# Five waits between and inside the stages of a two-layer RWKV, attention and expert kernel are rearranged

### What is the reference?

```python
# modulation: one row for the context, one for the latent tokens
m = silu(cvec) @ ada_w + ada_b
h = rmsnorm(y, norm_mix) * (1 + scale) + shift
# layer 0
dx = centred_shift(h) - h                  # 0.5 * (left + right neighbour) - h
xr, xw, xk, xv, xa, xg = [h + dx * mu[n] for n in range(6)]
r, k, v = xr @ w_r, xk @ w_k, xv @ w_v     # and small projections, then the scan
# layer 1
q, k, v = split(h @ w_qkv, 3)              # k and v of the context are outputs
# each layer, after the mixer
y = y + gate2 * hier_moe(modulate(y, norm_ffn, shift2, scale2))
# end
y_out = y * rsqrt(mean(y * y) + eps) * final_norm
```

### Which lines change?

Five things change. The modulation becomes part of the projections' block, and shifts, neighbour sums and mixes wait for single chunks. The store of the new values is awaited by the stage after the attention instead of in its own. The sixth side piece, and in layer 1 the broadcast gain of the last norm behind it, are issued after the first gather has landed. The last norm takes its sums of squares from transposed rows on ScalarE instead of by matmuls with a column of means. In the other expert stage the squares go to the mean matmuls unpaired.

```diff
-def phase_ada(k):
+def ada_stage(k):                # same work, as functions for one block with the projections
...
-            norm.shift_act(act, (0, 1, 2))
...
-            norm.shift_on(dve, nc.vector, (5, 6, 7), norm.moved_dve)
+        norm.shift_on(dve, nc.vector, (6, 7), norm.moved_dve)
...
 def phase_rwkv_project(k):
...
-            add_sides(0, 4)
-            dve.wait_ge(step, 6)
+            ada_vector(dve)
             for i, mu in enumerate(MU):
                 for c in range(DC):
+                    if i == 0 and c == 0:
+                        dve.wait_ge(norm.moved, 5)
+                        add_sides(0, 2)
+                        dve.wait_ge(step, 6)
+                    if i == 0 and c == 2:
+                        norm.shift_on(dve, nc.vector, (5,), norm.moved_dve)
+                        dve.wait_ge(norm.moved, 7)
+                        dve.wait_ge(norm.moved_pool, 2)
+                        add_sides(2, 4)
+                        dve.wait_ge(step, 12)
                     if i == 0 and c == 4:
+                        dve.wait_ge(norm.moved_pool, 4)
+                        dve.wait_ge(norm.moved_dve, 6)
                         add_sides(4, DC)
-                        dve.wait_ge(step, 12)
+                        dve.wait_ge(step, 18)
...
+            ada_sync(sp)
             for n in range(first + NS - 2, first + NS):
-                load_piece(k, sp, n, n)
+                load_piece(k, sp, n, first - DC)
...
-            prepare(0)
+            ada_scalar(act)
+            norm.shift_act(act, (0, 1))
+            act.wait_ge(norm.moved, 5)
+            prepare(0, 0, 2)
+            norm.shift_act(act, (2,))
+            act.wait_ge(norm.moved, 7)
+            prepare(0, 2, 3)
+            act.wait_ge(norm.moved_pool, 4)
+            prepare(0, 3, 5)
+            act.wait_ge(norm.moved_dve, 6)
+            prepare(0, 5, DC)
...
-            router.store(sp)     # in both expert stages; it issued the sixth side piece
...
 def expert_stage(k, router, layer, x_slab, name, v_gain, mod_at):
...
-        pe.wait_ge(x_added, 4)
-        for i in range(2):
-            pe.wait_ge(paired, i + 1)
-            norm.mean_of(i, squares[:, 2 * i, :])
-        for c in range(4, DC):
-            pe.wait_ge(norm.squared, c + 1)
-            norm.mean_of(c, squares[:, c, :])
         if mod_at is not None:
+            for c in range(DC):
+                pe.wait_ge(norm.squared, c + 1)
+                norm.mean_of(c, squares[:, c, :])
             norm.broadcast(pe)
         else:
+            for j, (bank, lo, hi) in enumerate(turned_parts):      # chunks 0-3, 4-6, 7
+                pe.wait_ge(x_added, 2 * hi)
+                for n in range(NT):
+                    for c in range(lo, hi):
+                        last = nc.tensor.transpose(turned_x(j, n)[:, P * (c - lo):P * (c - lo) + P], x[:, c, P * n:P * n + P], k.ident[:])
+                    last.then_inc(x_turned, 1)
             pe.wait_ge(x_gained, 4)
             for n in range(NT):
-                for g in range(2):
-                    for c in range(4 * g, 4 * g + 4):
-                        last = nc.tensor.transpose(k.psum[:, 1 + 3 * g + n, P * (c % 4):P * (c % 4) + P],
-                                                   (x if g else gained)[:, c, P * n:P * n + P], k.ident[:])
-                    last.then_inc(out_turned, 1)
+                pe.wait_ge(part_ok, n + 1)
+                for c in range(4):
+                    last = nc.tensor.transpose(turned_x(0, n)[:, P * c:P * c + P], gained[:, c, P * n:P * n + P], k.ident[:])
+                last.then_inc(gained_turned, 1)

     def sync(sp):
+        sp.wait_ge(gathered0, 16)
+        load_side(k, sp, layer, range(5, 6))
         if mod_at is None:
             sp.dma_start(gain_row, a["final_norm"].partition_broadcast(P)).then_inc(gain_in, 16)
...
-            pool.wait_ge(norm.squared, 2 * i + 2)
-            nc.gpsimd.tensor_tensor(squares[:, 2 * i, :], squares[:, 2 * i, :], squares[:, 2 * i + 1, :], ALU.add).then_inc(paired, 1)
...
+            for j in range(3):
+                for n in range(NT):
+                    act.wait_ge(x_turned, 3 * NT if j == 2 else NT * j + n + 1)
+                    if j or n:
+                        act.wait_ge(part_ok, NT * j + n)
+                    src = turned_x(j, n)
+                    nc.scalar.activation(squared[:, 0:src.shape[1]], src, ACT.Square, accum_out=sums[:, n, j:j + 1]).then_inc(part_ok, 1)
+            act.wait_ge(sums_ok, 1)
+            nc.scalar.activation(norm.root, total, ACT.Sqrt, bias=k.eps[:], scale=1.0 / D).then_inc(norm.rooted, 1)
...
+            dve.wait_ge(part_ok, 3 * NT)
+            nc.vector.tensor_reduce(total, sums, AX.X, ALU.add).then_inc(sums_ok, 1)
+            norm.invert(dve)
...
 def qkv_stage(k, norm):
...
-        sp.dma_start(a["new_v"][0, 0].rearrange("t h d -> t (h d)"), v3[:, 0, :]).then_inc(stored, 16)
-        sp.wait_ge(stored, 32)
+        sp.dma_start(a["new_v"][0, 0].rearrange("t h d -> t (h d)"), v3[:, 0, :]).then_inc(k.new_v_out, 16)
+        sp.wait_ge(stored, 16)
...
 def phase_na_out(k):
...
+            sp.wait_ge(k.new_v_out, 16)
             router.keep_shift(sp)
```

More of the change, by code:

```diff
@@ L155, in __init__ @@
         self.side = [self.slab[:, i, D:D + PIECE] for i in (S_PB, S_AF, S_K, S_V, S_NKK, S_PF)]
+        self.new_v_out = nc.alloc_semaphore(name="new_v_out")
         self.side_in = nc.alloc_semaphore(name="side_in")
@@ L494, in phase_ada @@
     squares = k.act3(S_AF)
[L496 to L527, removed]
-            for g in range(4):
[L529 to L532, removed]
-            norm.shift_act(act, (0, 1, 2))
[L535 to L553, removed]
-            norm.shift_on(dve, nc.vector, (5, 6, 7), norm.moved_dve)
@@ new lines, in tensor @@
+    def tensor(pe):
+        for c in range(DC):
+            if c < NS:
+                w = take_piece(k, pe, first + c)
+            else:
+                pe.wait_ge(k.head_in[c - NS], 16)
+                w = k.head[c - NS]
+            for g in range(4):
+                last = nc.tensor.matmul(k.psum[32 * g:32 * g + 32, 0, :], k.silu_c[:, c, 2:34], w[:, 512 * g:512 * g + 512],
+                                        start=c == 0, stop=c == DC - 1)
+            last.then_inc(multiplied, 1)
+            if c < NS:
+                k.used[first + c] = (multiplied, c + 1)
+            if c == 4:
+                norm.mean_of_total(pe, 3)
+            if c == 5:
+                norm.broadcast(pe)
+        pe.wait_ge(copied, 1)
+        for t in range(4):
+            last = nc.tensor.transpose(k.psum[:, 1, P * t:P * t + P], rows[:, P * t:P * t + P], k.ident[:])
+        last.then_inc(turned, 1)
@@ new lines, in sync, with scalar, gpsimd @@
+    def sync(sp):
+        prefetch(k, sp, first, first + DC - 2)
+    def scalar(act):
+        norm.warm_root()
+        for g in range(4):
+            nc.scalar.activation(squares[:, 2 * g:2 * g + 2, :], norm.x[:, 2 * g:2 * g + 2, :], ACT.Square).then_inc(norm.squared, 1)
+        norm.take_root(act, 1)
+        act.wait_ge(multiplied, DC)
+        nc.scalar.copy(rows, k.psum[:, 0, :]).then_inc(copied, 1)
+    def gpsimd(pool):
+        norm.shift_on(pool, nc.gpsimd, (3, 4), norm.moved_pool)
@@ new lines, in vector @@
+    def vector(dve):
+        for i, m in enumerate((4, 2)):
+            dve.wait_ge(norm.squared, 4) if i == 0 else dve.wait_ge(norm.added, 1)
+            nc.vector.tensor_tensor(squares[:, 0:m, :], squares[:, 0:m, :], squares[:, m:2 * m, :], ALU.add).then_inc(norm.added, 1)
+        dve.wait_ge(norm.added, 2)
+        nc.vector.tensor_tensor(norm.total, squares[:, 0, :], squares[:, 1, :], ALU.add).then_inc(norm.added, 1)
+        norm.invert(dve)
+        norm.scale(dve)
+        dve.wait_ge(turned, 1)
+        bias = k.vec[:, V_ADAB:V_ADAB + 16].rearrange("p (g t) -> p g t", g=4)
+        nc.vector.tensor_tensor(k.mod[:, 0:16, :].rearrange("p (g t) s -> p g t s", g=4), acc,
+                                bias.unsqueeze(3).to_broadcast([P, 4, 4, 2]), ALU.add).then_inc(added, 1)
+        dve.wait_ge(added, 1)
+        norm.gains()
+        norm.shift_on(dve, nc.vector, (6, 7), norm.moved_dve)
@@ L558, in phase_rwkv_project @@
+    return norm, (tensor, sync, scalar, gpsimd, vector)
 def phase_rwkv_project(k):
     nc = k.nc
+    norm, (ada_tensor, ada_sync, ada_scalar, ada_gpsimd, ada_vector) = ada_stage(k)
     first = k.taken
@@ L603, in _ @@
         def _(pe):
+            ada_tensor(pe)
             wide = [piece_cols(take_piece(k, pe, first + j)) for j in range(4)]
@@ L663, in _ @@
         def _(pool):
+            ada_gpsimd(pool)
+            pool.wait_ge(norm.moved, 5)
             nc.gpsimd.memset(zeros, 0.0).then_inc(zero_ok, 1)
@@ L671, in _, with prepare @@
         def _(act):
-            def prepare(i):
+            def prepare(i, lo=0, hi=DC):
                 if FREE[i]:
                     act.wait_ge(proj, FREE[i])
-                for c in range(DC):
```

(71 more changed lines are left out.)

### What does the profiler show before the change?

One profiled execution on the slowest core, in us unless ns is written; L12 is line 12 of the kernel. 1 busy time (PEld: TensorE's weight loads), 2 busy tenths in 40 slices (PEclk: granted clock), 3 DMA queues, 4 the chain that ended last, 5 costly groups with the idle time before them and its releaser, 6 DMA issues. The chain is left out here.

```text
span 1408.7 us, 21948 instructions
## 1 busy us (share of the span) xinstructions
PE 1240.6 (88%) x8829; PEld 870.8 (62%) x8829; DVE 504.6 (36%) x1136; ACT 350.5 (25%) x848; POOL 405.4 (29%) x724
## 2 busy tenths in 40 slices
PE   4799988999999999889599898899987794999997
PEld 2455865877788778635355565655775553566655
DVE  2530068555566655553411011310215424111114
ACT  2451144222222221242311111211126422111112
POOL 0100057554455533101133341000007611343411
PEclk9899989999999999999799999999988997999997
DMA  9852042766666622608579997795210077888852
GB/s 366 242 165 104 0 130 72 232 194 180 196 201 200 211 48 65 200 23 312 147 305 370 378 387 272 248 131 169 94 60 1 2 300 221 317 292 280 294 187 84
DMA packets 202581, 270.48 MB, mean 192 GB/s; under 512 B 94347, under 2 KB 155931, under 8 KB 186864
## 3 DMA queue, kind: packets, MB, share of 16 engines
q1 hardware_dynamic: 164208, 224.26, 47.3%
q0 software_dynamic: 18016, 34.34, 7.3%
q10 hardware_dynamic: 20256, 10.48, 3.7%
HBM read 302.73 MB, written 32.12 MB: 238 GB/s over the span
## 5 line engine op out<-in xcount | busy, mean ns | idle before, releaser
L2228 PE MATMUL psum<-ring,slab 128*64 128x256 f32 x896 | 187.4, 388 | 3.9 <-ACT slab L2389 2.3
L2228 PE MATMUL psum<-slab 128*64 128x256 f32 x832 | 170.2, 379 | 0.0
L2228 PEld LDWEIGHTS psum<-ring,slab 128*64 128x64 f32 x896 | 115.1, 140 | 58.7 <-issue 17.1
L2256 PE MATMUL psum<-ring,ws 128*64 128x512 f32 x224 | 97.5, 612 | 22.9 <-issue 14.4
L2228 PEld LDWEIGHTS psum<-slab 128*64 128x64 f32 x832 | 107.1, 137 | 3.6 <-issue 1.0
L2256 PE MATMUL psum<-slab,ws 128*64 128x512 f32 x208 | 90.9, 616 | 2.0 <-issue 2.0
L2439 DVE TENSOR_TENSOR ws<-ws,psum 128x256 f32<-128x256 f32 (+1 forms) x28 | 17.2, 614 | 203.5 <-PE psum L2228 190.7
L2722 POOL TENSOR_SCALAR ws<-ws 128x384 f32<-128x384 f32 x32 | 39.4, 1243 | 150.9 <-DVE ws L2792 150.9
L1269 DVE TENSOR_TENSOR ws<-psum,causal 128x512 f32<-128x512 f32 x96 | 63.6, 686 | 45.7 <-PE psum L875 44.6
L2351 POOL DMA_INDIRECT slab<-moe_w,slab x66 | 66.3, 1004 | 36.7 <-issue 18.3
L2256 PEld LDWEIGHTS psum<-ring,ws 128*64 128x64 f32 x224 | 27.6, 140 | 71.0 <-issue 71.0
(11 more groups left out here) (386 smaller groups left out, 2430.0 us busy)
## 6 DMA issues: line engine op xcount, KB each, us to landing
ring<-moe_w SPq DMA_DIRECT2D x84, 1024.0 KB
ring<-ada_w SPq DMA_DIRECT2D x46, 1024.0 KB, 9.2
ws<-inverses SPq DMA_DIRECT2D x48, 256.0 KB, 4.1
slab<-moe_w SPq DMA_DIRECT2D x12, 1024.0 KB, 9.4
ring<-na_w_qkv SPq DMA_DIRECT2D x12, 1024.0 KB
slab<-y_rows SPq DMA_DIRECT2D x12, 512.0 KB, 6.0
ring<-rwkv_w_r SPq DMA_DIRECT2D x4, 1024.0 KB
ring<-rwkv_w_k SPq DMA_DIRECT2D x4, 1024.0 KB
```

Source lines behind the costliest of these rows:

```text
L2228: last = nc.tensor.matmul(k.psum[BT * g:BT * g + BT, h_bank(s, kind), 0:DE], cols_[s % 2][:, c, BT * g:BT * g + BT], w[g][:, c, :], start= ...
L2256: last = nc.tensor.matmul(k.psum[BT * g:BT * g + BT, 5 + half, :], turned_hid[s % 2][:, P * f + BT * g:P * f + BT * g + BT], w[g][:, f, 51 ...
```

### What were the times without the change?

| what | value |
|---|---|
| median of 3 runs | 1417.29 us (1417.29 to 1417.58) |
| profiled execution, its own time | 1410.52 us |
| span of the profiled execution | 1408.7 us |
| TensorE busy (matmul) | 1240.6 us, 88% of the span |
| VectorE, GpSimd, ScalarE busy | 504.6, 405.4, 350.5 us |
| mean granted TensorE clock | 0.948 of full speed |
| HBM, mean over the span | 238 GB/s |

### Did it help?

The changed kernel takes 1404.24 us (median, 1400.31 to 1405.73) beside 1417.43 us for the kernel before: a ratio of 0.99, with a 95% interval of 0.9878 to 0.9923. That is 13.2 us less. The traced execution shows only 5.2 us of it, 1403.5 against 1408.7 us of span; where the rest went was the first question.

What follows compares the result with a forecast made beforehand. Most of the span was taken as TensorE at work, with gains only where it idles: 2.5 + 1.8 + 4.5 + 3 + 0.7 + 5.5 = 18 us, less 1.5, giving 1401.5 us, 8 times in 10 between 1395 and 1409.

Steps and rivals of the forecast that it cites:

- its deduction: Whole kernel: 1.5 us taken off the summed gains of 18 us, for transfers that collide in their new places.
- Last norm by squares of the turned rows on ScalarE, 5.5 us: Last norm: transposes run while residuals arrive, ScalarE sums nine squares, only scaling follows; about 5.5 us less.
- First gather without the two transfers beside the rows added into DRAM: Routers: piece and gain broadcast issued behind the gather, token lists become the limit; 4.5 us in layer 1, 3 in layer 0.
- Attention that no longer waits for the store of the new values, 1.8 us: Attention start: not waiting for the new values' store gives back about half of TensorE's 3.97 us idle, 1.8 us.
- Start of the projections without the barrier, on two chunks instead of four, 2.5 us: Start of projections: first matmul at about 41.0 instead of 43.58 us, with two chunks summed first; 2.5 us.
- Each gain moves everything behind it and the gains add: Whole span: the change acts where TensorE stands idle, so gains add, to 18 us before the deduction.
- a lower clock as its way to lose: TensorE, whole span: fewer pauses, lower clock, 1.5% more busy time, about 1421 us; slower by over 0.2% had chance 0.05.
- The 0.7 us for the unpaired squares in layer 0: First expert stage's norm: loses its paired sums on GpSimd, about 0.7 us gained.

### Why the prediction held, and where it did not

The time was forecast at 1401.5 us and came out at 1404.24 us, inside the range. The main cause of the gain is the shorter last norm together with the sooner gathers: with the last norm alone put back the kernel took 1407.88 us, and with the two transfers alone put back ahead of the first gather 1408.93 us, beside 1403.74 us with both changed on the same chip. These two differences, 4.1 and 5.2 us, lie inside the spread of single runs (1397.1 to 1413.0 us), so their sizes rest on the traces: there the norm is worth 6.8 us, the transfers 4.1 us in layer 1 and less in layer 0. That the total came so near is in part luck: two of the steps below failed, the traced spans fell by 5.2 and 8.5 us where 15.8 us were forecast, and the forecast's own terms, less its deduction, give 1400.8 us from 1417.29 us and not 1401.5.

- *Last norm by squares of the turned rows on ScalarE, 5.5 us.* Right in kind, small by 1.3 us. The squares of the turned rows took the place of 6.56 us of matmuls with the means and 4.74 us of transposes. ScalarE became the chain, nine squares from 1389.45 to 1395.11 us, and the outputs then needed 2.4 us of scaling instead of waiting for transposes.
- *First gather without the two transfers beside the rows added into DRAM: 4.5 us in layer 1 and 3 us in layer 0, with the token lists as the new limit.* This step failed in its limit and, for layer 0, in its size. The first gather still waits 8.38 and 8.42 us for the rows that are added into DRAM, now without company: 1.84 us less in layer 0 and 3.88 us less in layer 1. The token lists were done 3.1 us ahead of the gather in both layers. In the kernel before they were done 4.9 us (layer 0) and 7.0 us (layer 1) ahead of it, so as the limit they would have given more than was forecast; that layer 1's 4.1 us lies near 4.5 us is luck. The adds alone keep the DMA engines busy (a share of 0.98 over 8 us of the wait in layer 1), so taking 1 MB (layer 0) or 1.5 MB (layer 1) away does not bring the gather down to the lists. Nor were these transfers issued ahead of the rows, as the forecast has it: they followed the first of the rows by 0.1 to 0.5 us. In layer 0 the experts' stage gave some 1.6 us of its 2.3 us back; its traces with the early transfer (160.1 to 162.2 us) and the late one (162.0 to 165.1 us) nearly touch, so that this is a lean, not a proof. The Trainium skill's page "DMA: Bandwidth & Descriptors", section "Issuing engines are not separate DMA queues", says that transfers issued by different engines end up interleaved on the same 16 DMA engines; the trace agrees, since loads that SyncE issues lengthen the landing of rows that GpSimd issues (12.24 against 8.42 us of wait in layer 1).
- *Attention that no longer waits for the store of the new values, 1.8 us.* It gave 1.6 us, of which 1.1 us is idle time ahead of the first scores: it fell from 3.97 to 2.91 us.
- *Start of the projections without the barrier, on two chunks instead of four, 2.5 us.* It gave 1.7 us. The first mixed chunk was ready earlier, but in four of five traces TensorE then waited for the last piece of the first projection's weights; in the fifth it was still VectorE that released it.
- *Each gain moves everything behind it and the gains add.* This is what failed. With the modulation merged into the projections' stage the scan took 363.6 to 366.8 us in five traces, and without it 357.9 to 358.2 us in three. In its second block TensorE waits for inverted blocks from DRAM, 1.65 to 3.43 us with the merged stage. After that its granted clock, taken microsecond by microsecond, reads 0.50, the lower of the two levels (1.2 and 2.4 GHz), for 10 to 17 us: 16 matmuls take 3.62 us instead of 1.95 us. The Trainium skill's page "TensorE: Matmul & The Clock Gate", section "HAM oscillation — how this bites in real kernels", describes matmuls that start at the lower clock after waits for DMA; the trace agrees with 3.62 against 1.95 us, though in one of the five traces the clock stayed at 1.00 for some 2 us after the matmuls had begun again. The forecast had named a lower clock as its way to lose, but as a loss over the whole span, about 18.6 us.

What stays open: how much of the scan's loss is in the timed runs, and why the first block's transfers, and with them the wait, are later with the merged stage. The kernel before also waited 2.80 us in one trace, and lost less there. In five of the eight traces, with and without the merged stage, a late block of the scan ran at a clock of 0.90 and took 33.1 instead of 30.1 us, so that 3 us of the scan come and go by themselves. The cuts without the scan add up to 14.9 us (1.7, 2.3 less 1.6, 1.6, 4.1 and 6.8) and the timed medians differ by 13.2 us; with the scan they add up to 8.4 us, and two traced pairs of spans differ by 5.2 and 8.5 us. The kernel before ran between 1407.5 and 1422.9 us, and its two traced executions (1410.52 and 1414.34 us) lie below the medians taken with them (1417.29 and 1416.61 us), so it too may have slow scans that no trace caught. By time the merged stage alone is 0.23% slower with an interval that reaches 0.05% faster. It brought no gain that can be measured, though it takes 1.7 us out of the start.

The 0.7 us for the unpaired squares in layer 0 could not be told from the spread of that stretch.

### What carries over to other kernels?

When a chain waits for a transfer, look at what else was issued in the microseconds ahead of it, and move what is wanted only much later behind it; then ask what the transfer takes alone, since that is the new limit. A reduction that sits at the end behind all its inputs is worth spreading over the time in which the inputs still arrive, on an engine that is free. Microseconds saved ahead of a stage that trades small blocks with DRAM can be lost in it: compare the stages behind the change as well as those inside it, in more than one trace.

### What did the runs show of the hardware?

- In the scan's second block, a wait of TensorE of 1.65 to 3.43 us for a transfer was followed by 7 to 17 us at a granted clock of 0.50 (six traces), although the engine was busy again all the while; after 0.80 and 0.89 us in the same place the clock stayed at 1.00 (two traces). Here is a trace of the kernel before with a wait of 2.80 us; about 7 us are at the lower rate, as the second and third line, and the fifth is back at the full one:

```profile
241.00 2.61 PE L1010 MATMUL psum<-ws 128*128 128x64 f32 x16 [2.80 <-DMA ws<-inverses]
243.40 3.62 PE L1018 MATMUL psum<-ws 128*128 128x64 f32 x16
246.82 1.91 PE L866 MATMUL psum<-ident,ws 128*128 128x128 f32 x8
248.52 2.14 PE L1010 MATMUL psum<-ws 128*128 128x64 f32 x16
250.50 1.95 PE L1018 MATMUL psum<-ws 128*128 128x64 f32 x16
```

- Rows that are added into DRAM (512 KB a transfer, three in flight) landed 7.4 us after issue (median) with nothing beside them and 11.8 us with 1.5 MB of other loads issued beside them.
